# State-space tables of rotations made on GpSimd between two weight tiles, in place of VectorE

### What is the reference?

```python
def s5_ssm(u, a_re, a_im, b_re, b_im, c_re, c_im, d, log_dt):
    ...
    lam = lax.complex(a_re.astype(jnp.float32), a_im.astype(jnp.float32))
    dt = jnp.exp(log_dt.astype(jnp.float32))[:, None]
    lam_bar = jnp.exp(lam * dt)
    ...
    bu = jnp.einsum("blgh,gph->blgp", uf.astype(jnp.complex64), b_bar)
    a_elems = jnp.broadcast_to(lam_bar, bu.shape)
    ...
    _, states = lax.associative_scan(combine, (a_elems, bu), axis=1)
    c_c = lax.complex(c_re.astype(jnp.float32), c_im.astype(jnp.float32))
    y = jnp.einsum("blgp,ghp->blgh", states, c_c).real
    y = y + d.astype(jnp.float32).reshape(SSM_GROUPS, SSM_GROUP) * uf
```

### What was edited?

`rotations`, six VectorE operations for a feature tile, goes. `state_turns` makes the same tables with six operations on GpSimd, with its scratch in another buffer. It is called in GpSimd's loop over the weight tiles, before the tile three behind the first job that follows step 2 of the previous feature tile (for the first one: that follows step -1). It waits for the angles' cosines and sines (`coef`) and, but for the first feature tile of a layer, for the end of the previous tile's states (`z`); `states` on VectorE waits for the new semaphore `turns`.

```diff
--- before.py
+++ after.py
@@ -560,7 +560,7 @@
         s_sqk1, s_sqm1, s_var = sem("squares_scaled"), sem("squares_scaled_summed"), sem("norm1_variance")
         s_fin = sem("final_norm")
         names = ("dt args coef wb w1 g_out g_sb wbt wt_sb u2 u2_sb ug ug_sb e z1 z yc yc_sb yt ypre ys "
-                 "ysplit glu_out toep_clear").split()
+                 "ysplit glu_out toep_clear turns").split()
         v = {n: sem("ssm_" + n) for n in names}
         s_rawt, s_rot, s_rope = sem("rope_in"), sem("rotated"), sem("roped")
         s_vraw, s_vt, s_vtok = sem("v_raw"), sem("v_transposed"), sem("v_tok")
@@ -968,9 +968,41 @@
                     ins = pool.tensor_scalar(p[:, a], p[:, a], st[:, 8 + a:9 + a], gate, ALU.mult, ALU.mult)
                     ins.then_inc(s_prob if a else c_pool, 1)
 
+            def state_turns(f):
+
+                l, ft = divmod(f, FEATURE_TILES)
+                g = slice(ft * SSM_G, (ft + 1) * SSM_G)
+                ab = lambda a: a.rearrange("p g (a b) -> p g a b", b=8)
+                ea = lambda a: a[:, g, 8:16].unsqueeze(3).to_broadcast([P, SSM_G, 8, 8])
+                eb = lambda a: a[:, g, 0:8].unsqueeze(2).to_broadcast([P, SSM_G, 8, 8])
+                pt = ab(work(R2, 7168, [P, SSM_G, SSM_C]))
+                pool.wait_ge(v["coef"], 2 * l + 2)
+                if ft:
+                    pool.wait_ge(v["z"], f)
+                t_ = pool.tensor_tensor
+                t_(ab(rotC), ea(csB), eb(csB), ALU.mult)
+                t_(pt, ea(snB), eb(snB), ALU.mult).then_inc(c_pool, 1)
+                pool.wait_ge(c_pool, 4 * f + 1)
+                t_(ab(rotC), ab(rotC), pt, ALU.subtract).then_inc(c_pool, 1)
+                pool.wait_ge(c_pool, 4 * f + 2)
+                t_(ab(rotS), ea(snB), eb(csB), ALU.mult)
+                t_(pt, ea(csB), eb(snB), ALU.mult).then_inc(c_pool, 1)
+                pool.wait_ge(c_pool, 4 * f + 3)
+                t_(ab(rotS), ab(rotS), pt, ALU.add).then_inc(v["turns"], 1)
+                pool.sem_inc(c_pool, 1)
+
+            turns_before = {}
+            for l in range(DEPTH):
+                plan = mixer_plan(l)
+                for ft in range(FEATURE_TILES):
+                    after = plan.index(("ssm", 4 * ft - 2 if ft else -1))
+                    key = next(key for what, key in plan[after:] if what == "job" and key in tile_of)
+                    turns_before[tile_of[key] + SPLIT_SLOTS] = l * FEATURE_TILES + ft
             for n in range(len(weights)):
                 if n in norm_before:
                     norm_low_parts(norm_before[n])
+                if n in turns_before:
+                    state_turns(turns_before[n])
                 if n == tile_of["out2", 0] + SPLIT_SLOTS:
                     for u in units2:
                         if u["kind"] != "cmp":
@@ -2281,25 +2313,13 @@
                     tt(pw, jh(Li[:, g], 9), hj(Z2[:, i * half:(i + 1) * half], 9), ALU.mult)
                     tt(w, w, pw, ALU.add, v["w1"] if i else None)
 
-            def rotations(ft):
-
-                ab = lambda a: a.rearrange("p g (a b) -> p g a b", b=8)
-                ea = lambda a: a[:, groups(ft), 8:16].unsqueeze(3).to_broadcast([P, SSM_G, 8, 8])
-                eb = lambda a: a[:, groups(ft), 0:8].unsqueeze(2).to_broadcast([P, SSM_G, 8, 8])
-                pt = pwork[:, 0:SEQ].rearrange("p (g a b) -> p g a b", g=SSM_G, a=8)
-                tt(ab(rotC), ea(csB), eb(csB), ALU.mult)
-                tt(pt, ea(snB), eb(snB), ALU.mult)
-                tt(ab(rotC), ab(rotC), pt, ALU.subtract)
-                tt(ab(rotS), ea(snB), eb(csB), ALU.mult)
-                tt(pt, ea(csB), eb(snB), ALU.mult)
-                tt(ab(rotS), ab(rotS), pt, ALU.add)
-
             def states(f):
 
                 ft = f % FEATURE_TILES
                 by_group = lambda a: a.rearrange("p (g c) -> p g c", g=SSM_G)
                 e0, e1 = by_group(psS[:, 0, :]), by_group(psS[:, 1, :])
                 dve.wait_ge(v["e"], f + 1)
+                dve.wait_ge(v["turns"], f + 1)
                 z0 = by_group(pwork[:, 0:SEQ])
                 re, im = slice(0, SSM_STATE), slice(SSM_STATE, P)
                 tt(z0, e0, rotC, ALU.mult)
@@ -2324,7 +2344,6 @@
                             uT[:, ft - 1].rearrange("p (c j) -> p c j", j=SSM_T), par(("ssm_d", l), ft - 1),
                             psO[:, :].rearrange("p (j c) -> p c j", j=SSM_T), ALU.mult, ALU.add, v["ypre"])
                     if ft < FEATURE_TILES:
-                        rotations(ft)
                         by_group = decay.rearrange("p (g c) -> p g c", g=SSM_G)
                         do(dve.tensor_copy(by_group, mag8[:, groups(ft)].unsqueeze(2).to_broadcast([P, SSM_G, SSM_C])))
                         do(dve.memset(by_group[:, :, 0:1], 0.0))
```

### What did one profiled run look like?

The page is one execution under the profiler, slowest core; times in us unless marked ns, Lnnn a source line. Parts: engine busy times, 40 slices in busy tenths (PEclk is TensorE's granted clock), DMA queues, the critical chain, the costliest instruction groups (busy, mean ns, idle before and its releaser), DMA issues.

```text
span 2522.6 us, 33251 instructions
## 1 busy us (share of the span) xinstructions
PE 2433.3 (96%) x12455; PEld 1950.5 (77%) x12455; DVE 1231.0 (49%) x2254; ACT 929.1 (37%) x1470; POOL 1223.1 (48%) x1590
## 2 busy tenths in 40 slices
PE   7899999999999999999999999998988998999999
PEld 5778777888888778877788878887665677788887
DVE  6884653452335668356333143254678844511211
ACT  5233442432322532244242232243436654423322
POOL 3443445555556645354555555564333432555554
PEclk9999999999999999999999999999999999999999
DMA  4222222332222232222233223232310011223232
GB/s 158 85 81 74 91 67 92 108 105 98 96 97 92 93 101 79 82 84 72 88 101 123 96 90 100 88 105 70 115 61 9 1 42 34 100 93 101 93 100 92
DMA packets 81151, 218.06 MB, mean 86 GB/s; under 512 B 15840, under 2 KB 25440, under 8 KB 80608
## 3 DMA queue, kind: packets, MB, share of 16 engines
q1 hardware_dynamic: 61776, 200.43, 24.4%
q10 hardware_dynamic: 19216, 15.51, 2.2%
HBM read 207.26 MB, written 2.10 MB: 83 GB/s over the span
## 4 chain that ended last, share of the span: by engine, by line
PE 84%; DVE 11%; issue 2%; ACT 2%; ACTq 1%; POOL 1%; DMA 0%; DVEq 0%
PE psG L1010 25%; PE psG L1012 25%; PE psG L1011 25%; DVE work_b L2068 1%; PE psT L1189 1%; PE psS L1166 1%; PE psO L1222 1%; DVE tmp L2068 1%; DVE work_m L2068 1%; DVE work_b L2398 1%; PE psS L1097 1%; DVE work_b L2533 1%; ACTq L1717 1%; DVE max L2532 1%; DVE small_work L2068 1%
## 5 line engine op out<-in xcount | busy, mean ns | idle before, releaser
L949 POOL TENSOR_TENSOR w_lo<-w_raw,w_hi 128x256 fp32r<-128x256 f32 x1478 | 1152.0, 810 | 1187.4 <-ACT w_hi L1586 1187.3
L1010 PE MATMUL psG<-h_hi,w_hi 128*128 128x512 f32 x1872 | 747.4, 399 | 12.3 <-POOL w_lo L949 4.1
L1011 PE MATMUL psG<-h_lo,w_hi 128*128 128x512 f32 x1872 | 734.0, 392 | 0.0
L1012 PE MATMUL psG<-h_hi,w_lo 128*128 128x512 f32 x1872 | 733.9, 392 | 0.0
L1586 ACT ACTIVATE w_hi<-w_raw 128x1024 fp32r<-128x1024 f32 (+3 forms) x416 | 402.9, 969 | 501.5 <-PE psG L1012 486.4
L1010 PEld LDWEIGHTS psG<-h_hi,w_hi 128*128 128x128 f32 x1872 | 354.8, 190 | 102.2 <-issue 18.8
L1012 PEld LDWEIGHTS psG<-h_hi,w_lo 128*128 128x128 f32 x1872 | 354.4, 189 | 75.3
L1011 PEld LDWEIGHTS psG<-h_lo,w_hi 128*128 128x128 f32 x1872 | 355.1, 190 | 72.4 <-issue 1.7
L1010 PE MATMUL psG<-m_hi,w_hi 128*128 128x512 f32 x800 | 311.8, 390 | 1.1 <-DVE m_lo L2068 1.1
L1012 PE MATMUL psG<-m_hi,w_lo 128*128 128x512 f32 x800 | 311.4, 389 | 0.0
L1011 PE MATMUL psG<-m_lo,w_hi 128*128 128x512 f32 x800 | 311.4, 389 | 0.0
(11 more groups left out here) (374 smaller groups left out, 2617.4 us busy)
## 6 DMA issues: line engine op xcount, KB each, us to landing
w_raw<-wstream SPq DMA_DIRECT2D x326, 512.0 KB, 3.3
w_raw<-wstream SPq DMA_DIRECT2D x64, 256.0 KB, 2.6
w_raw<-wstream SPq DMA_DIRECT2D x16, 384.0 KB, 3.0
work_b<-work_b ACTq DMA_DIRECT2D x16, 256.0 KB, 3.7
work_b<-cmpw ACTq DMA_DIRECT2D x2, 2048.0 KB, 8.6
x<-xT SPq DMA_DIRECT2D x4, 512.0 KB, 7.1
small_work<-ssmp ACTq DMA_DIRECT2D x8, 256.0 KB, 2.8
outT<-x SPq DMA_DIRECT2D x8, 256.0 KB, 2.0
```

The costliest lines, as they stand in the source:

```text
L949: ins = pool.tensor_tensor(lo[:, c], w[:, c], hi[:, c].bitcast(F32), ALU.subtract)
L1010: pe.matmul(out, whi, hi, start=(k == 0), stop=False)
L1011: pe.matmul(out, whi, lo, start=False, stop=False)
L1012: ins = pe.matmul(out, wlo, hi, start=False, stop=(k == K - 1))
```

### What were the times without the change?

| | |
|---|---|
| time, median of 3 runs | 2523.43 us (2518.66 to 2524.77) |
| profiled execution, its own time | 2524.5 us |
| span of the profiled execution | 2522.6 us |
| busy PE / PEld | 2433.3 / 1950.5 us |
| busy DVE / ACT / POOL | 1231.0 / 929.1 / 1223.1 us |
| chain that ended last, by engine | PE 84%, DVE 11%, issue 2%, ACT 2%, ACTq 1%, POOL 1% |

### Faster or slower?

The kernel now needs 0.95% more time.

The changed kernel takes 2544.78 us (median of 3 runs, 2543.57 to 2548.05) against 2523.43 us before. The ratio is 1.0095, 95% interval 1.0082 to 1.0108: slower by about 21 us. The profiled execution has a span of 2542.9 us, 20.3 us more than before.

A forecast was written before the change was run, and what follows sets the result against it. The prediction took TensorE as the limit in the mixer stage, with VectorE having spare time behind the moved work. It summed 0 to 2 us less and 1 to 6 us more to about 2.5 us slower, 2526 us, range 2519 to 2536.

The forecast's parts named there:

- Taking the work off VectorE gains 0 to 2 us: Mixer stage: six microseconds removed per tile, 48 over eight tiles, become longer VectorE waits for TensorE; gain 0 to 2 us.
- Six table operations take GpSimd 8 to 10 us: GpSimd, per feature tile: six operations are 8.0 us, perhaps 10 us with semaphores and VectorE at work beside them.
- The weights' low parts come in time; 0 to 2 us of stall: Tightest place: weights split near 1007.7 us, TensorE wants them after transposes ending at 1007.8; 0 to 2 us stall there.
- Interference costs 1 to 4 us in all: If GpSimd's work slows VectorE operations, a few chains that TensorE waits for grow, by 1 to 4 us in all.
- If a table operation took 2.4 us, the time would near 2545 us: GpSimd's tables: at 2.4 us per operation each tile is late by some 5 us, time near 2545 us; no chance given.
- VectorE's chains might run less disturbed, for 2515 us: Where GpSimd no longer splits weights beside VectorE's states and matrices, up to 8 us of waits go; no separate chance given.

### Why was the prediction wrong?

The forecast was 2526 us, range 2519 to 2536; the time is 2544.78 us, 21 us above before. The main cause is interference: GpSimd's table operations, and the weight pieces that pile up behind them, run at the same time as VectorE's output matrices, which TensorE waits for next, and slow them. The six 128x576 operations of a feature tile are 48 in all; their busy time is 41.2 us before and 62.5 us after, summed over the four groups of that shape, and TensorE's wait for them rose from 3.0 to 20.1 us. With the same six GpSimd operations added to the kernel before, VectorE's tables kept and no reader of the new ones, the kernel took 2545.02 us; with the tables made behind the matrices it took 2524.05 us, where the kernel before took 2520.09 us in the same series, and the 48 operations took 41.3 us.

- *Taking the work off VectorE gains 0 to 2 us.* Right. With no tables on any engine, VectorE was busy 37 us less (the prediction counted 48) and the kernel took 2521.97 us, ratio 1.0006 (0.9997 to 1.0016). VectorE waited for TensorE behind the tables, and it waits longer without them.
- *Six table operations take GpSimd 8 to 10 us.* Right: their means are 1133, 1235, 1464, 1340, 1492 and 1569 ns, 8.2 us together.
- *The weights' low parts come in time; 0 to 2 us of stall.* Right: TensorE's wait for them is 4.1 us before and after.
- *Interference costs 1 to 4 us in all.* This is the step that failed, by its size: TensorE's wait for the slowed matrices grew by 17.1 us, of the 20.3 us that the profiled span grew. The mechanism was named, from tables that took 1.14 us each on VectorE where the same shape took 0.69, but it was priced as a few chains here and there. The overlooked fact was in the plan of the steps. The tables may start when the states are done, and three short operations later VectorE makes the output matrices of the next tile. So GpSimd's tables ran beside the matrices in six of the eight feature tiles, in a seventh the weight pieces that had piled up behind them did, and TensorE waited in those seven. Of the 48 operations 18 took 1.50 to 1.73 us beside tables (none before), 27 took 1.13 to 1.18, nearly all beside weight pieces (11 before), and 0.76 is the time alone.
- *If a table operation took 2.4 us, the time would near 2545 us.* The time came out there for another reason: the operations took 1.13 to 1.57 us on average and the weights were not late.
- *VectorE's chains might run less disturbed, for 2515 us.* It went the other way; even with GpSimd idle in place of the tables until the matrices were done the time was 2523.35 us, ratio 1.0009.

A late matrix can also cost TensorE its clock. In the changed kernel, after waits of 5.89 and 3.64 us for the matrices, the next 16 products took 3.60 us at a granted clock of 0.50, the lower of its levels of 1.2 and 2.4 GHz; after a wait of 2.46 us they took 1.92 us at 1.00. But the products of the first tile had taken 2.70 us at 0.68 before the change too, and TensorE's busy time over the whole span is 2433.3 us before and 2433.5 us after. So these profiles do not show the clock as a part of the loss.

What collides with these two-input operations is reading: in the place of the tables, GpSimd's memsets left the 128x576 operations beside them at 0.76 us and the kernel at 2523.99 us (ratio 1.0005), while operations with one tensor input made them 1.13 us and the kernel 2539.94 us (ratio 1.0070). The last number holds some lateness of weights as well (a wait of 7.9 us for low parts, 4.1 before). It does not take a common tile: weight pieces read `w_raw` and `w_hi`, which the matrices do not touch, and slow them to 1.16 us. The Trainium skill says in "SBUF — State Buffer" (SBUF is the on-chip memory in which all tiles here lie whose names do not begin with `ps`; those are in PSUM, where TensorE's products land), section "SBUF: two separate sides", that VectorE and GpSimd share a pair of ports, and that a VectorE operation with two SBUF inputs takes it "only against a GpSimd op that reads SBUF". The trace agrees: 0.76 us beside memsets, 1.13 beside one input, 1.51 to 1.73 beside two. The page also says that the pair is held for the whole instruction and the other engine is fully blocked. That is more than was measured: a VectorE operation of 0.76 us and a one-input operation of 0.69 in strict turns would take 1.45 us a pair, and the VectorE operations, each beside one of the others, followed each other every 1.17.

### What carries over to other kernels?

Work moved to GpSimd is not off VectorE's path when it runs beside VectorE operations that read two SBUF operands: here each of those became up to 2.3 times as long (0.76 to 1.73 us). Ask at which event the moved work is released and what VectorE does next; if TensorE waits for that, release the work behind it. And first look whether the engine that is relieved waits right behind the moved work, for then the relief is worth nothing: here 37 us less work on VectorE left the time as it was (ratio 1.0006).

### What did the runs show of the hardware?

VectorE operations with one operand in PSUM were not slowed: `work_m<-psS,work_m` and `tmp<-psG,tmp` stay at 0.69 us in the changed kernel. A copy of 128x512 with one SBUF input was slowed: 0.43 us alone, and 1.29 us in one place beside GpSimd's tables when these had been moved behind the matrices.

GpSimd's memsets, which read nothing, left the matrices' operations, which have two SBUF inputs, at 0.76 us. A cast of 128x512, with one input, was not left alone: beside the memsets it took 0.56 us in one place, where it takes 0.43 us by itself.
